# A hybrid attention block: VectorE writes the gated heads itself, and attention steps of two groups in pairs 3 to 8

**Profiler page.** One profiled execution on the slowest core, in us unless ns is written; L12 is line 12 of the kernel. 1 busy time (PEld: TensorE's weight loads), 2 busy tenths in 40 slices (PEclk: granted clock), 3 DMA queues, 4 the chain that ended last, 5 costly groups with the idle time before them and its releaser, 6 DMA issues.

```text
span 2120.3 us, 62149 instructions; the slowest of 8 cores (2112.6 to 2120.3 us)
## 1 busy us (share of the span) xinstructions
PE 1994.3 (94%) x21184; PEld 1171.8 (55%) x21184; DVE 977.3 (46%) x2210; ACT 1435.6 (68%) x1888; POOL 1325.5 (63%) x2142
## 2 busy tenths in 40 slices
PE   1699999999999999999999999999999999999976
PEld 0355555555655565555555555556566565655643
DVE  1466655555443444334246665555444433433412
ACT  0034556667778888888884455667777888888884
POOL 3245556666666677676674566666766667766653
PEclk9799999999999999999999999999999999999988
DMA  8524443333322232322224533333333232322102
GB/s 157 104 68 98 101 94 100 84 89 88 89 76 69 59 84 71 69 51 70 49 69 103 125 96 94 93 94 74 78 84 88 60 84 56 83 51 45 52 11 71
DMA packets 238124, 168.54 MB, mean 79 GB/s; under 512 B 199552, under 2 KB 207872, under 8 KB 237824
## 3 DMA queue, kind: packets, MB, share of 16 engines
q1 hardware_dynamic: 232320, 154.06, 30.0%
q0 software_dynamic: 5504, 10.50, 3.0%
HBM read 93.24 MB, written 33.55 MB: 60 GB/s over the span
## 4 chain that ended last, share of the span: by engine, by line
PE 88%; issue 3%; DVE 2%; DMA 2%; POOL 2%; ACT 2%; SPq 0%; DVEq 0%; POOLq 0%; ACTq 0%
PE pj L445 31%; PE pS L463 15%; PE pO L487 13%; PE pj L532 11%; PE pj L583 11%; PE pS L468 2%; ACT PT L636 1%; DMA dT_s<-dT 1%; PE pj L563 1%; POOL VS L895 1%; PE pj L555 1%; PE pj L548 1%; DMA cst<-cossin 1%; PE pj L520 1%; PE pj L564 1%
## 5 line engine op out<-in xcount | busy, mean ns | idle before, releaser
L636 ACT ACTIVATE PT<-pS 128x1024 bf16<-128x1024 f32 (+1 forms) x1088 | 1068.6, 998 | 414.9 <-PE pS L463 322.7
L895 POOL TENSOR_TENSOR VS<-VA,w 128x260 bf16<-128x260 bf16 x1088 | 688.9, 653 | 229.4 <-ACT w L608 117.2
L445 PE MATMUL pj<-W,uT 128*128 128x512 bf16 x3072 | 766.6, 383 | 3.1 <-DVE gfox L762 1.6
L487 PEld LDWEIGHTS pO<-VS,PT 128*128 128x128 bf16 x8448 | 395.7, 98 | 226.6 <-issue 93.0
L487 PE MATMUL pO<-VS,PT 128*128 128x65 bf16 x8448 | 446.1, 194 | 30.1 <-ACT PT L636 12.5
L445 PEld LDWEIGHTS pj<-W,uT 128*128 128x128 bf16 x3072 | 262.3, 98 | 338.4 <-issue 108.5
L463 PE MATMUL pS<-QT,KT 64*128 64x256 bf16 (+1 forms) x4352 | 422.1, 272 | 0.0
L532 PE MATMUL pj<-uT,W 128*128 128x256 bf16 x2048 | 263.4, 275 | 14.5 <-DVE QT L784 6.5
L583 PE MATMUL pj<-WO,mixT 128*128 128x512 bf16 x1008 | 256.2, 384 | 0.6 <-DVE gfox L762 0.3
L532 PEld LDWEIGHTS pj<-uT,W 128*128 128x128 bf16 x2048 | 188.2, 98 | 64.4 <-issue 41.7
L664 DVE TENSOR_TENSOR t_cos<-pj,cst 128x512 f32<-128x512 f32 x128 | 87.9, 687 | 205.7 <-PE pj L445 197.8
(11 more groups left out here) (82 smaller groups left out, 1728.3 us busy)
## 6 DMA issues: line engine op xcount, KB each, us to landing
xin<-x SPq DMA_DIRECT2D x64, 512.0 KB, 4.0
xres<-x SPq DMA_DIRECT2D x64, 512.0 KB, 4.4
y<-o_sb SPq DMA_DIRECT2D x64, 512.0 KB, 4.4
W<-w_in POOLq DMA_DIRECT2D x8, 514.0 KB, 23.9
W<-w_in POOLq DMA_DIRECT2D x8, 512.0 KB, 53.5
cst<-cossin SPq DMA_DIRECT2D x64, 64.0 KB, 3.5
WO<-w_out POOLq DMA_DIRECT2D x8, 256.0 KB, 35.9
rqkT<-qk SPq DMA_TRANSPOSE x62, 3.1
```

Of the source, the lines that this page charges most:

```text
L445: m = e.matmul(pj[b][:, :], lhsT=uT[(g // 2) % 2][:, kc, (g % 2) * 128:(g % 2 + 1) * 128], rhs=W[:, kc, COL[stage]:COL[stage] + 512], star ...
L487: m = e.matmul(pO[:, o:o + 65], lhsT=PT[:, k % N_PT, hh, c0:c0 + 128], rhs=VS[:, k % N_VS, x, hh, :], start=(jj == 0 and x == 0 and r == 0 ...
L636: e.activation(out=PT[:, g % N_PT, :, 0:n], in_=pS[g % 2][:, :, 0:n], func=AF.Exp, scale=0.125).then_inc(pt_full, 1)
L895: e.tensor_tensor(out=VS[:, g % N_VS, :, :, :], in0=VA[:, 2 * jj:2 * jj + 2, 2 * hp:2 * hp + 2, :], in1=bcast_ap(w[:, 2 * jj, 2 * hp:2 * h ...
```

**Timings so far.**

- median of 3 runs: 2118.21 us (2115.88 to 2121.37)
- profiled execution: 2121.91 us, span of its slowest core 2120.3 us
- TensorE matmuls busy: 1994.3 us, 94%
- ScalarE busy: 1435.6 us, 68%
- GpSimd busy: 1325.5 us, 63%; of it L906, the gate multiply, 93.9 us
- VectorE busy: 977.3 us, 46%
- TensorE busy in 106 to 2000 us: 1864.5 of 1894 us

**Reference program.**

```python
u = rms_norm(x, pre_norm_gain)
fq, fk, fv, fz, ff, rq, rk, rv, rz = split(u @ w_in)        # 8 attention heads of 64, 4 retention heads of 128
c = cumsum(log_sigmoid(ff + bias))                          # per attention head
p = softmax(fq @ fk.T / 8 + c[t] - c[s], causal)            # forgetting attention over 4096 tokens
fox = (p @ fv) * silu(fz)
ret = group_norm(retention(rotary(rq), rotary(rk), rv)) * silu(rz)
y = x + rms_norm(concat(fox, ret) @ w_out, post_norm_gain)
```

**Change tried.** The gate multiply moves from GpSimd to VectorE: after the reciprocal, four instructions (one for each tile and head) multiply accumulator, reciprocal and gate and write `mixed`; `o_fox` and the semaphore `mulf_done` go. In pairs 3 to 8 of each sequence a step takes two groups of one pair of heads: both value blocks, then both score blocks. In the second iteration (it == 1) the late stages come right after the second tile's keys and no longer at its end. The order of stages is changed in places (retention state before its output; projections of keys, values and gates moved). In the last but two iteration the gate projections no longer count as cost when steps are spread. Ten matmuls on a bank that nobody reads stand ahead of the last two tiles' transposes.

```diff
+DOUBLE = (2, 3, 4, 5, 6, 7)
...
+            width = 2 if p % self.NP in DOUBLE else 1
+            for hp in range(4):
+                lo = self.number(p, hp, 0)
+                hi = lo + p % self.NP + 1
+                while lo < hi:
+                    k1 = min(lo + width, hi)
+                    self.step.append((lo, k1))
+                    lo = k1
...
+        for k0, k1 in self.step:
+            self.values.append((lo, max(lo, k1 - 2)))
+            lo = max(lo, k1 - 2)
...
-        while clock["vs"] < last and clock["vs"] <= s + VS_AHEAD:
+        while clock["vs"] < last and clock["vs"] < gr.values[s][0] + N_VS:
...
-            late = [x for x in here if x[0] in second or (x[0] == "wscale" and x[2] == 1)]
-            here = [x for x in here if x not in late] + late
+            cut = here.index(("rk", 1, 1)) + 1
+            late = [x for x in here[:cut] if x[0] in second or (x[0] == "wscale" and x[2] == 1)]
+            here = [x for x in here[:cut] if x not in late] + late + here[cut:]
...
-            spent += cost
+            spent += 0.0 if it == TP + 1 and entry[0] == "fz" else cost
...
+                    if g == NG - COLD_M:
+                        for _ in range(10):
+                            e.matmul(pS[0][:, 1, :], lhsT=ident[:, :], rhs=bcast_ap(maskneg[:, 0:1], [[128, 128], [0, 4], [1, 128]]), start=True, stop=True)
...
-                    if g >= 2:
-                        values(g - 2)
-                    if g < gr.n:
-                        scores(g)
+                    for k in range(*gr.values[g]):
+                        values(k)
+                    for k in range(*gr.step[g]):
+                        if k < gr.n:
+                            scores(k)
...
-                    e.tensor_tensor(out=o_fox[:, :, :].rearrange("p r (h d) -> p (r h) d", h=2),
-                                    in0=bcast_ap(pO[:, 0:1], [[512, 128], [65, 4], [1, 64]]),
-                                    in1=bcast_ap(orec[:, 0:1], [[4, 128], [1, 4], [0, 64]]), op=ALU.mult).then_inc(o_taken, 1)
+                    for r in range(2):
+                        for hh in range(2):
+                            c = 2 * r + hh
+                            d0 = hp * 128 + hh * 64
+                            t = e.scalar_tensor_tensor(out=mixed[:, m0 + r, d0:d0 + 64], in0=pO[:, 65 * c:65 * c + 64], scalar=orec[:, c:c + 1],
+                                                       in1=gfox[:, r, d0:d0 + 64], op0=ALU.mult, op1=ALU.mult)
+                    t.then_inc(o_taken, 1)
...
-                    e.tensor_tensor(out=mixed[:, m0:m0 + 2, hp * 128:(hp + 1) * 128], in0=o_fox[:, :, :],
-                                    in1=gfox[:, :, hp * 128:(hp + 1) * 128], op=ALU.mult).then_inc(mulf_done, 1)
```

More of the change, by code:

```diff
@@ L28 @@
 COLD_M = 2
-VS_AHEAD = 2
+DOUBLE = (2, 3, 4, 5, 6, 7)
 COL = {"fq": 0, "fk": 512, "fv": 1024, "fz": 1536, "ff": 2048, "rq": 2056, "rk": 2568, "rv": 3080, "rz": 3592}
@@ L84, in __init__ @@
         self.n = len(self.of)
+        self.step = []
+        self.step_of_pair = []
+        for p in range(self.n_pairs):
+            self.step_of_pair.append(len(self.step))
+            width = 2 if p % self.NP in DOUBLE else 1
[6 more added lines that the diff above has]
+                    lo = k1
+        self.step_of_pair.append(len(self.step))
+        self.step += [(self.n, self.n + 1), (self.n + 1, self.n + 2)]
+        self.values = []
+        lo = 0
+        for k0, k1 in self.step:
+            self.values.append((lo, max(lo, k1 - 2)))
+            lo = max(lo, k1 - 2)
     def number(self, p, hp, jj):
@@ L106 @@
 wscale B 0 / ff B / gn cb / load_cs b / f_add B / rq a 0 / load c / rq a 1 / rot_q a / load_cs a / square c / radd_q a /
-rot_k a / fz ca 0 / fz ca 1 / tanh_f ca / gate_f ca / rstd c / rk a 0 / rk a 1 / mt e / lf B / fz cb 0 / fz cb 1 / radd_k a /
-gate_f cb / rv a 0 / tanh_f cb / rt a / rv a 1 / rz a 0 / rz a 1 / rvs a / tanh_r a / xn c / xt c / gate_r a / csum B /
+fz ca 0 / fz ca 1 / tanh_f ca / gate_f ca / mt e / rstd c / rk a 0 / rot_k a / rk a 1 / lf B / radd_k a / fz cb 0 / fz cb 1 /
+xn c / rv a 0 / tanh_f cb / gate_f cb / rz a 0 / rz a 1 / rv a 1 / rvs a / tanh_r a / rt a / xt c / gate_r a / csum B /
 out0 e 0 / out0 e 1 / osq0 e / og0 e / cumsum B / out1 e 0 / out1 e 1 / Sd a / osq1 e / mt f / load d / sc a / orstd e /
[L110 to L114, removed]
+og1 e / wscale B 1 / fqk0 B 0 / fqk0 B 1 / fqk0_out B / st a / kv a / stb a / ro a / post e / oret a / rq b 0 / rq b 1 /
+out0 f 0 / out0 f 1 / rot_q b / radd_q b / store e / bn a / reload f / osq0 f / rk b 0 / rk b 1 / out1 f 0 / gr a / radd_k b /
+out1 f 1 / og0 f / rot_k b / osq1 f / gn a / og1 f / rvs b / post f / orstd f / rv b 0 / rv b 1 / rz b 0 / rz b 1 / tanh_r b /
+rt b / gate_r b / fqk1 B 0 / rstd d / square d / kv b / reload e+ / fqk1 B 1 / fqk1_out B / sc b / Sd b / st b / fqk2 B 0 /
+store f / fqk2 B 1 / xn d / ro b / oret b / stb b / fqk2_out B / fqk3 B 0 / fqk3 B 1 / bn b / fv a 0 / xt d / gr b / fv a 1 /
 fv_out a / fv b 0 / fv b 1 / fv_out b / fqk3_out B / wohalf B
@@ L137, in att_step @@
         last = gr.first[p + 1] if p is not None else gr.n
-        if p is not None and s == gr.first[p]:
+        k0, k1 = gr.step[s]
+        if p is not None and k0 == gr.first[p]:
             plan.append(("aw", p, 0))
             plan.append(("w", p, 0))
-        while clock["vs"] < last and clock["vs"] <= s + VS_AHEAD:
+        while clock["vs"] < last and clock["vs"] < gr.values[s][0] + N_VS:
             plan.append(("vs", clock["vs"], 0))
@@ L144, in att_step @@
         plan.append(("att", s, 0))
-        if s >= 2 and gr.is_last(s - 2):
-            pp, hp, jj = gr.of[s - 2]
-            plan.append(("nrm", 4 * pp + hp, 0))
+        for k in range(*gr.values[s]):
+            if gr.is_last(k):
+                pp, hp, jj = gr.of[k]
+                plan.append(("nrm", 4 * pp + hp, 0))
     stages = iteration_stages()
@@ L160, in make_plan @@
                 here.append((stage, tile[who], part))
-        n = gr.first[C + 1] - gr.first[C] if C is not None else (2 if it == TP + 2 else 0)
+        n = gr.step_of_pair[C + 1] - gr.step_of_pair[C] if C is not None else (2 if it == TP + 2 else 0)
         if it == 1:
             second = ("fqk0", "fqk1", "fqk2", "fqk3", "fqk0_out", "fqk1_out", "fqk2_out", "fqk3_out", "fv", "fv_out", "wohalf")
-            late = [x for x in here if x[0] in second or (x[0] == "wscale" and x[2] == 1)]
-            here = [x for x in here if x not in late] + late
+            cut = here.index(("rk", 1, 1)) + 1
+            late = [x for x in here[:cut] if x[0] in second or (x[0] == "wscale" and x[2] == 1)]
+            here = [x for x in here[:cut] if x not in late] + late + here[cut:]
         total = sum(COST.get(x[0], 0.0) for x in here)
-        early = min(n, 2)
+        early = min(n, 1 if C is not None and gr.step[gr.step_of_pair[C]][1] > gr.first[C] + 1 else 2)
         rest = n - early
@@ L287, in build_nc @@
         o_ret = sb("o_ret", [128, 512], F32)
-        o_fox = sb("o_fox", [128, 2, 128], F32)
         PT = sb("PT", [128, N_PT, 2, 512], BF16)
@@ L336, in build_nc @@
         o_taken = sem("o_taken")
-        mulf_done = sem("mulf_done")
         sq_done = sem("sq_done")
@@ L420, in sp_program @@
                 elif stage == "mt" and g < NG - COLD_M:
-                    e.wait_ge(mulf_done, 4 * (g // 2 + 1))
+                    e.wait_ge(o_taken, 4 * (g // 2 + 1))
                     e.wait_ge(gn_done, g + 1)
@@ L615, in act_program @@
                     if g > 1:
-                        e.wait_ge(mulf_done, 4 * (g // 2))
+                        e.wait_ge(o_taken, 4 * (g // 2))
                     bank, b = wait_full(e, "fz", g)
@@ L632, in act_program @@
                                  func=AF.Copy).then_inc(pj_taken[b], 1)
[L633 to L636, removed]
+                elif stage == "att":
+                    for k in range(*gr.step[g]):
+                        if k < gr.n:
+                            e.wait_ge(s_full, k + 1)
+                            n = 384 if gr.is_last(k) else 512
+                            e.activation(out=PT[:, k % N_PT, :, 0:n], in_=pS[k % 2][:, :, 0:n], func=AF.Exp, scale=0.125).then_inc(pt_full, 1)
                 elif stage in ("osq0", "osq1"):
@@ L797, in dve_program @@
                     mark(e.reciprocal(out=orec[:, :], in_=bcast_ap(pO[:, 64:65], [[512, 128], [65, 4]])))
-                    if g > 0:
-                        e.wait_ge(mulf_done, g)
-                    settle()
-                    e.tensor_tensor(out=o_fox[:, :, :].rearrange("p r (h d) -> p (r h) d", h=2),
-                                    in0=bcast_ap(pO[:, 0:1], [[512, 128], [65, 4], [1, 64]]),
-                                    in1=bcast_ap(orec[:, 0:1], [[4, 128], [1, 4], [0, 64]]), op=ALU.mult).then_inc(o_taken, 1)
+                    m0 = (2 * p) % 4
+                    if hp == 0:
```

(6 more changed lines are left out.)

**Estimate beforehand.** TensorE's own instruction stream was taken as the bound from 106 us to 2000 us. Terms: -10 (double steps) + 8 (longer hold) - 2 (end) - 4 (start) = -8 us, giving 2110 us, range 2095 to 2125.

**Effect.** The kernel needs nearly the same time, 0.39% less.

The changed kernel takes 2110.4 to 2111.4 us in its undisturbed runs, 0.9961 of the kernel before (95% interval 0.9946 to 0.9975), so 8.3 us less. Other runs of both kernels, in which the cores of one die had a lower granted clock than the other's, are left out of every ratio here. The profiled execution took 2110.37 us, with a span of 2108.4 us on its slowest core; the median span of its eight cores is 2104.4 us (2114.6 us before).

The account below looks back on a forecast made before the run.

Parts of the forecast that it names:

- The bound: From 106 us to 2000 us TensorE's own instruction stream limits; only what shortens it or makes it wait counts.
- Double steps: Pairs 3 to 8, both sequences: 120 merges remove switches between score and value matmuls; -10 us, at most 13 us.
- The longer hold: Ends of head pairs, pairs 9 to 16: accumulator bank comes free 0.5 us later; +8 us.
- The start: Second projections move into the wait for the second key tile; -4 us.
- The end: Ten dummy matmuls fill the 2.1 us wait, output matmuls after it may run at full clock; -2 us.
- The other side: Fixed 0.11 us belongs to each matmul, pairing saves nothing; exponentials leave waits, hold costs 16 us: 2128 us; slower had 0.19.

**Why the total was right, and its terms were not.**

The main cause of the measured outcome is the steps of two groups in pairs 3 to 8. With steps of one group and all else as changed the kernel took 2133.9 to 2136.4 us; as changed it took 2110.4 to 2111.4 us, and 2118.2 us before. Most of that gain is lost again to the accumulator's longer hold: with the bank freed by one multiply and the gate in a second instruction of VectorE (the early release below) the kernel took 2094.4 to 2102.2 us. By the median span of the cores of one execution each: 2114.6 us before; 2107.0 us with single steps and the early release; 2088.1 us when the double steps are added (-18.9 us); 2104.4 us when VectorE's long hold is added (+16.3 us). The ratios of all times to the kernel before give some 17 and 12.5 us for these two steps, so the terms are known to some 4 us at best.

**The bound.** It was said that TensorE's own instruction stream is the bound from 106 us on, and that only what shortens or stalls it counts. That held: GpSimd's busy time fell by 65 us, and in pairs 9 to 16, where it fell by 20 us and there were no double steps, the time rose.

**Double steps, forecast -10 us and at most -13 us, measured -18.9 us** (with the early release, 17.3 us of it in pairs 3 to 8; -25.5 us with the long hold). The mechanism was right, the term was mis-sized. The forecast gave a fixed cost of about 0.11 us to each score block alone, times 120 merges. The value block has one as well: 16 value matmuls in one block take 0.60 us and 8 take 0.35 us, so 0.10 us is saved there and 0.12 us in the scores. With 120 merges that is some 25 to 26 us. Of it, TensorE gave back a part in waits, for weighted values, exponentials and copies out of a projection bank: in pairs 3 to 8 of the first sequence its listed idle time is 7.9 us with double and 4.4 us with single steps, both with the early release (means of the cores). That the switch between blocks pays, and not the fewer breaks in the projections, is shown by the kernel that kept the steps but alternated values and scores: two groups took 1.35 us again and pairs 3 to 8 took 9.3 us more in each sequence. The Trainium skill, "TensorEngine Tiling (Array Packing)", section Tiling Modes, says that a change of the tiling mode drains TensorE. The traces agree as far as they go: the score matmuls use 64 rows, the value matmuls 128, and joining two groups, which takes away two changes, saved 0.21 us, so about 0.1 us a change. That it is a drain, no run here shows by itself; the page gives no size.

**The longer hold, forecast +8 us, measured +16.3 us.** The hold itself was sized well, 0.45 us more against an estimated 0.5 us. The step that failed is the number of ends that feel it: it was assumed that the seven ends with a listed wait lose 0.5 us each and those with half a projection between lose perhaps 0.1 us (if these are all the other 57, the two add up to 9.2 us and not 8). Pairs 9 to 16 of the first sequence have 32 ends and got 9.0 us longer, 0.28 us for each of them; from the last values of one head pair to the first of the next it was 51.1 us in the sum of the 32 ends before, 61.0 us changed and 51.4 us with the early release. Of the 16.3 us, 12.9 us lie in pairs 9 to 16 of the first and 9 to 14 of the second sequence; 5.2 us lie in the last stretch, where the granted clock differed too, and pairs 3 to 8 gave 2.6 us back. TensorE's timeline of one such end, before and changed, from the last values of one head pair to the first of the next. Before:

```profile
899.53 0.35 PE L487 MATMUL pO<-VS,PT 128*128 128x65 bf16 x6
899.82 0.39 PE L463 MATMUL pS<-QT,KT 64*128 64x256 bf16 x4
900.14 1.04 PE L583 MATMUL pj<-WO,mixT 128*128 128x512 bf16 x4
901.01 0.41 PE L487 MATMUL pO<-VS,PT 128*128 128x65 bf16 x8
```

Changed:

```profile
885.39 0.35 PE L511 MATMUL pO<-VS,PT 128*128 128x65 bf16 x6
885.67 0.39 PE L487 MATMUL pS<-QT,KT 64*128 64x256 bf16 x4
886.00 1.04 PE L612 MATMUL pj<-WO,mixT 128*128 128x512 bf16 x4
887.21 0.41 PE L511 MATMUL pO<-VS,PT 128*128 128x65 bf16 x8 [0.18 <-DVE mixed L839]
```

The distance went from 1.48 to 1.82 us. Of the 0.34 us only 0.18 us is listed as idle, because a matmul's recorded time runs over the next one's start. So the listed waits, 6.9 us in 24 places in pairs 9 to 16, understate the cost, and a part of it is hidden in busy time, which rose by 3.3 us in pairs 9 to 16 for the same matmuls. In the kernel before, this end had no listed wait, and the forecast took that for slack.

**The start, forecast -4 us, measured about -9 us, by another way.** The forecast had the second projections, moved next to the second tile's keys, fill a wait. With that move alone undone the second iteration took 56.9 us against 56.0 us, 66.0 us before. With the move kept and the old order of stages it took 59.4 us. Each suffices for much of it; the new order of stages, which puts projections between the rotation of the keys and the transposes that wait for it, for the most. That wait fell from 8.9 to 2.2 us. The order was not weighed in the forecast at all, and it is worth more than the start: with only the old order put back the median span of the cores was 2119.3 us against 2104.4 us, of which 6.5 us are in pairs 3 to 8. That part goes with the double steps: with single steps, the new order and the early release pairs 3 to 8 took 322.6 and 322.5 us, and 321.3 and 322.0 us before. Which stage's new place does it was not tried.

**The end, forecast -2 us, measured about zero.** The forecast had ten dummy matmuls fill a 2.1 us wait, so that the output matmuls behind it run at the full clock. TensorE's timeline of the slowest core from the last values on, first the output matmuls before:

```profile
2100.87 5.20 PE L583 MATMUL pj<-WO,mixT 128*128 128x512 bf16 x16 [0.16 <-DVE mixT L688]
2105.91 3.62 PE L583 MATMUL pj<-WO,uT 128*128 128x512 bf16 x16
```

Changed:

```profile
2084.15 0.49 PE L511 MATMUL pO<-VS,PT 128*128 128x65 bf16 x6 [0.71 <-ACT PT L667]
2084.45 4.46 PE L534 MATMUL pS<-mask_s,ident_s 128*128 128x512 bf16 x10
2088.69 1.63 PE L520 MATMUL pS<-ident_s,mixed 128*128 128x128 bf16 x16
2090.77 3.61 PE L612 MATMUL pj<-WO,mixT 128*128 128x512 bf16 x16 [0.44 <-DVE mixT L719]
2094.22 1.03 PE L612 MATMUL pj<-WO,uT 128*128 128x512 bf16 x4
```

VectorE had written the last gated heads at 2086.31 us, but the ten dummy matmuls ran to 2088.69 us, at a granted clock of 0.50, the 1.2 GHz level. The output matmuls then ran at 1.00, 16 of them in 3.45 us from start to start against 5.04 us before. On this core, what the clock gave, the dummies had taken: from the last values to the end of the span it was 24.1 us before and 24.3 us after. But the dummies were so long because the granted clock had already been at 0.50 for 16 us and more when they began, and that on seven of the eight cores. On core 1, where it was at 1.00, they took 2.23 us:

```profile
2078.66 2.32 PE L534 MATMUL pS<-mask_s,ident_s 128*128 128x512 bf16 x10
2080.89 1.05 PE L520 MATMUL pS<-ident_s,mixed 128*128 128x128 bf16 x16
2082.51 3.61 PE L612 MATMUL pj<-WO,mixT 128*128 128x512 bf16 x16 [0.57 <-DVE mixT L719]
```

There the last values to the end took 21.7 us, against 23.7 to 24.6 us on the cores before: the forecast's 2 us, lost on the other seven. With the early release seven cores were at 1.00 there, and took 21.8 to 22.9 us. So the step that failed is the clock at which the dummies run. In the five kernels with the long hold 38 of 40 cores had a stretch of 17 us and more at 0.50 that took in the last values, and in the two with the early release 5 of 16 cores; that the hold brings the clock down is not shown. All this was read from the traces; the dummies were not tried by themselves.

**The other side.** The rival was that the fixed cost belongs to each matmul and pairing saves nothing, and that waits for two exponentials in a row come up. The first is refuted by the single and the alternating steps. The second was there, but small: 1.1 us a sequence in pairs 3 to 8. Its price for the longer hold, 16 us, was nearer to the measured one than the forecast's 8 us.

So the total, 2110 us forecast and 2110.4 to 2111.4 us measured, was met by luck: two terms were each forecast at about half their size and had opposite signs, and the start gave twice its forecast where the end gave nothing. Both terms were too small in a like way: a cost at the edges of a block was looked for only where a listed gap or a row pointed at it. Not tried by themselves were the weighted values issued further ahead and the gate projections no longer counted near the end; with single steps and the early release, all that is left of the change is worth 7.6 us, and the start alone gives about 9 us.

**What to carry to other kernels.**

Where a saturated TensorE alternates between short blocks of 64 and 128 rows, it pays to join two groups: about 0.2 us for each two joined. More than two were not tried. When two engines' work is fused to save an engine that isn't the bound, the release of the shared bank is what to price, and fusing may be worse than a short first instruction that frees it: that version took 2094.4 to 2102.2 us here, the fused one 2110.4 to 2111.4 us. A kernel without listed waits may have no slack at a hand-over: one that grew by 0.34 us from start to start listed 0.18 us of idle time. The distance before and after is the measure, not the idle column.

**What was not expected of the hardware.**

Four multiplies of 64 columns out of the accumulator took 0.86 us together and 277 ns each, so they follow one another every 0.19 us ((0.86 - 0.277) / 3); one multiply of the same 256 columns took 0.42 us. The Trainium skill, "VectorE: DVE Perf Modes", section "The TRN2 errata — SBUF-src ops pay a fixed extra latency per instruction", gives VectorE 120 cycles and one for each column, at 0.96 GHz, from the accumulator memory. An estimate from this is 0.19 us for 64 columns, and the trace agrees from start to start. For 256 columns the estimate is 0.39 us, and the trace shows a recorded 0.42 us.

A filler of 4.2 us at the lower granted clock (0.50, 1.2 GHz) was followed by output matmuls at the full one (1.00, 2.4 GHz); without it, 2.1 us of waiting and the transposes at 0.50 were followed by another 3.2 us of output matmuls at 0.50. Core 1 of the changed kernel had the same 1.14 us wait at the last change of head pair as the slowest core, but there TensorE stayed at 1.00, where the slowest fell to 0.50 for 23.9 us (0.5 us after that wait); what makes the difference is open.
